# Decay rows in four buffers, one decay to a job, and N in the jobs behind the query projection of a gated DeltaNet layer

## The chip, the cores and the metric

The program runs on the 8 cores of one Trainium2 chip. Each core has five engines that run side by side and meet only at semaphores: TensorE (matmuls), VectorE, ScalarE, GpSimd and SyncE, whose queue here issues every DMA. In the views they are PE (PEld for its weight loads), DVE, ACT, POOL and SP. The metric is the device time of the slowest core in microseconds; less is better. About 1% is what a measurement of this kernel can tell from no change.

## What is computed

One layer of a hybrid decoder (1024 tokens, width 1024): adaLN and RMSNorm, one input projection, a gated DeltaNet mixer with 8 heads (keys of 128, values of 256), gate, output projection, residual, final norm. Cut to what matters here:

```python
qkv = silu(causal_short_conv(h @ w_in, conv_w))      # 4 taps; q, k, v, then k and q are normalised
g = -exp(a_log) * softplus(a + dt_bias)              # per token and head
gc = cumsum(g)                                       # within a chunk
decay = exp(where(i >= j, gc[i] - gc[j], -inf))
A = strict_lower((beta * k) @ k.T * decay)           # the kernel's N
u, w = solve(I + A, ...)                             # triangular, per chunk
# a scan over the chunks carries the state S
```

The kernel uses chunks of 128 tokens, 8 per head. A core computes the output of its own 128 tokens, from the tokens up to them.

## The kernel before, in words

Heads are worked in two groups of four. The input projection is cut into 56 jobs, 28 to a group (`JOBS`). For each head there are three: the keys of the first 512 tokens (k, half 0), of the second (k, half 1), and the queries of the last chunk (q, 132 columns instead of 512). Jobs 0 to 11 are these for heads 0 to 3 and jobs 12 to 27 the values; jobs 28 to 39 are those of heads 4 to 7, and 40 to 55 their values. Each job is 24 matmuls in split fp32 (high and low part). ScalarE evacuates its bank (`evacuate`: a copy and the last tap), VectorE adds three taps (`conv`), ScalarE computes tanh and VectorE finishes SiLU (`silu`, L1133, the SiLU pass). Two banks alternate, so job n starts when job n - 2 is evacuated: TensorE waits for `evacuated` at n - 1.

Beside the jobs run side works, put into lists by hand: `SIDES[n]` is what every engine does in its step n, in the order of `_RANK`. Step n of ScalarE is: split a weight tile (`split_hi`) that is due before, evacuate job n - 1, split a tile that is due beside, then the side works with tanh of job n - 1 among them. Step n of VectorE holds the taps and SiLU pass of job n - 1. The side works that matter:

- gram (h, half): TensorE, in the middle of a job, multiplies k by its transpose for four chunks (L669). It needs the SiLU pass of that key half. VectorE then takes the squares of its diagonal (L1157), GpSimd turns them into reciprocal norms, and VectorE makes tables of them (norm).
- decay (h, half): a row of summed g for four chunks comes from DRAM, broadcast to 128 partitions (`load_row`, L429, 256 KB as the profile counts it). ScalarE makes four Relu against each token's own sum (L895) and one Exp (L903). GpSimd multiplies the last chunk by a mask (`dec7`).
- n (h, half): VectorE multiplies the Gram product, a scale and the decay into N (L1169). SP stores it (`store_n`) and loads it again as blocks of 32 (`load_blocks`). A Gram bank comes free with it: the Gram product of event e waits for the N of event e - 4.
- invert: VectorE inverts the blocks of all four heads of a group, from job 14 (or 42) on.

Events are numbered e = 2h + half. The steps of the decays and of N stand in two tables by group, `DECAY_SLOTS` and `N_SLOTS`. In group 0 there are two decays in steps 5, 7 and 9; in group 1 there is one in each of its steps 2, 3, 5, 6, 8, 9, 11 and 12. In ScalarE's step with decays, tanh is put first already:

```python
if "decay" in kinds and "tables" not in kinds:
    first = 0
```

The rows land in two buffers in `scratch`, Relu writes in place, and Exp writes into two other buffers in `pm`. A row is loaded when the Exp two events before is done, and Exp waits for the N two events before and for `dec7`. SP issues everything in one order: for each job its weight tile (which waits until the tile two before is split), then the DMAs of its side works in the order of the list. A `store_n` there holds whatever stands behind it until N is made.

Of the kernel before, what the change touches and what calls it, by code (L numbers as in the profile page):

```python
# [7 lines left out]
ALU = mybir.AluOpType  # L8
ACT = mybir.ActivationFunctionType
# [22 lines left out]
HCH = NCH // 2  # L32
GROUPS = 2
GH = HEADS // GROUPS
# [34 lines left out]

DECAY_SLOTS = ((5, 5, 7, 7, 9, 9, 11, 12), (2, 3, 5, 6, 8, 9, 11, 12))
N_SLOTS = ((6, 8, 10, 13), (4, 7, 10, 13))
MERGE_SLOTS = ((22, 22), (23, 23))
CHAIN_SLOTS = (24, 24, 25, 25, 26, 26, 27, 27)
SIDES = [[] for _ in range(len(JOBS) + 2)]
# [82 lines left out]
def build(nc, x, x_own, valid, c, ada_mod, ada_gate, mod_rows, gate_row, w_all, w_ba, conv_w, a_log, dt_bias,  # L159
          head_norm_w, final_norm_w, out):  # L160
    ctx = ExitStack()
    with ctx:  # L162
# [3 lines left out]
        def sem(name):  # L166
            return ctx.enter_context(nc.semaphore(name))
# [16 lines left out]
        pm = sb("pm", [P, 2, NCH, 64])  # L184
        scratch = sb("scratch", [P, 2, NCH, P])
        dec7 = sb("dec7", [P, GH, P])
# [4 lines left out]
        upto = sb("upto", [P, P])  # L191
# [27 lines left out]


        ap, kt = scratch[:, 0, 0:GH, :], scratch[:, 0, GH:, :]
        gc_row = [scratch[:, 1, n * HCH:(n + 1) * HCH, :] for n in range(2)]
        gc_rows = v01[0:HEADS * NCH, 0, 0, 0:P]
        from_mid = v01[:, 0, HCH, 0:P]
        decays = [pm[:, n].rearrange("p c w -> p (c w)").rearrange("p (c t) -> p c t", c=HCH) for n in range(2)]
        o_junk = ap[:, 0:2, :].rearrange("p a t -> p (a t)")
        blk_v = blk[:, :, :].rearrange("p s (i j) -> p s i j", i=BLK)
        blk_yt, blk_y = blk_v[:, 0], blk_v[:, 1]
# [105 lines left out]
        raw_in = [sem(f"raw_in{i}") for i in range(2)]  # L334
        x_in = [sem(f"x_in{i}") for i in range(NCH)]
        ada_in = [sem(f"ada_in{i}") for i in range(6)]
        row_in = [sem(f"row_in{i}") for i in range(2)]
        t_in = [sem(f"t_in{i}") for i in range(GH)]
        u_in = [sem(f"u_in{i}") for i in range(GH)]
        gate_in = [sem(f"gate_in{i}") for i in range(4)]  # L340
# [2 lines left out]
        def wait(eng, name, value):  # L343
            if value > 0:
                eng.wait_ge(S[name], value)
# [40 lines left out]
        def _(sp):  # L386
# [32 lines left out]
            def load_row(e):  # L419
                h, half = divmod(e, 2)  # L420
                if e == 0:
                    sp.wait_ge(S["gc_rows_out"], 1)
                    sp.dma_start(gc_dram, gc_rows).then_inc(S["gc_stored"], 16)
                    sp.wait_ge(S["gc_stored"], 16)
                wait(sp, "decay_exp", e - 1)
                wait(sp, "merge_d", 2 * GH * (h // GH))
                at = (h * NCH + half * HCH) * P
                row = bass.AP(gc_dram.tensor, at, [[0, P], [P, HCH], [1, P]])
                sp.dma_start(gc_row[e % 2], row).then_inc(row_in[e % 2], 16)  # L429

            def store_n(h, half):
                sp.wait_ge(S["n_done"], 2 * h + half + 1)
# [43 lines left out]
            for n, (kind, h, m, s) in enumerate(JOBS):  # L476
                for side in SIDES[n]:
                    if side[0] == "invert" and side[2] == 0:
                        load_blocks(GH * side[1] + GH - 1)
                if s == 0 and TILE[n] + 2 < OUT_TILE:  # L480
                    load_tile(TILE[n] + 2)
                elif kind == "v" and s == 1 and TILE[n] + 3 < OUT_TILE:
                    load_tile(TILE[n] + 3)
                for side in SIDES[n]:
                    if side[0] == "n":
                        if side[2] == 0 and side[1] % GH > 0:
                            load_blocks(side[1] - 1)
                        store_n(side[1], side[2])
                    elif side[0] == "exponents":
                        load_row(2 * GH * side[1])  # L490
                    elif side[0] == "decay" and (2 * side[1] + side[2] + 1) % (2 * GH) > 0:
                        load_row(2 * side[1] + side[2] + 1)
                    elif side[0] == "spread":
                        g, pair = side[1:]
                        if pair == 0:
                            sp.wait_ge(S["base_done"], g + 1)
                            for r, (b, stored) in enumerate(((blk_y, "t_stored"), (blk_yt, "u_stored"))):
                                sp.dma_start(t_dram[g, r], b.rearrange("p i j -> p (i j)")).then_inc(S[stored], 16)
                        for spread in (spread_t, spread_u):
                            for i in range(2):  # L500
                                spread(GH * g + 2 * pair + i)
# [334 lines left out]
        def _(act):  # L836
            go = nc.scalar.activation
# [51 lines left out]

            def decay_exp(h, half):  # L890
                e = 2 * h + half
                act.wait_ge(row_in[e % 2], 16 * (e // 2 + 1))
                act.wait_ge(S["pos_gc_out"], 1)
                for c in range(HCH):
                    p = go(gc_row[half][:, c, :], gc_row[half][:, c, :], ACT.Relu, scale=-1.0,  # L895
                           bias=pos_gc[:, h, half * HCH + c:half * HCH + c + 1])
                p.then_inc(S["row_clamped"], 1)
                act.wait_ge(S["row_clamped"], e + 1)
                wait(act, "n_done", e - 1)
                wait(act, "dec7_done", h)  # L900
                if e == 2 * GH:
                    wait(act, "merge_d", 2 * GH)
                go(decays[half], gc_row[half], ACT.Exp, scale=-1.0).then_inc(S["decay_exp"], 1)  # L903

            def queries(g, part):
                if part == 0:
# [200 lines left out]
        def _(dve):  # L1107
            stt = nc.vector.scalar_tensor_tensor
            tt = nc.vector.tensor_tensor
# [51 lines left out]
            def make_n(h, half):  # L1161
                e = 2 * h + half
                dve.wait_ge(S["decay_exp"], e + 1)
                dve.wait_ge(S["k_scalar"], 4 * h + 3)
                if h >= GH:
                    dve.wait_ge(S["o_done"], 1 + (h % GH) // 2)
                for c in range(HCH):
                    j = half * HCH + c
                    i = stt(out=nv[:, h % GH, j, :], in0=bank[GRAM_BANK[e % 4]][:, c * P:(c + 1) * P], scalar=s_tab[:, h, j:j + 1],  # L1169
                            in1=decays[half][:, c, :], op0=ALU.mult, op1=ALU.mult)  # L1170
                i.then_inc(S["n_done"], 1)

            STEPS = 2 * (BLK - 1) + 2
# [310 lines left out]
        def _(pool):  # L1484
# [40 lines left out]
            def mask_decay(h, half):  # L1525
                if half == 1:
                    pool.wait_ge(S["decay_exp"], 2 * h + 2)
                    if h >= GH:
                        pool.wait_ge(S["a_out"], 1)
                    tt(dec7[:, h % GH, :], decays[1][:, HCH - 1, :], upto[:, :], ALU.mult).then_inc(S["dec7_done"], 1)  # L1530

            def power_o(n):
                h = O_ORDER[n]
# [33 lines left out]
            def zero_u(h):  # L1567
                if h % GH < 2:
                    pool.wait_ge(S["q_back"], h // GH + 1)
                    pool.wait_ge(S["decay_exp"], 2 * GH * (h // GH + 1))  # L1570
                    wait(pool, "o_out", GH * (h // GH))
                else:
                    pool.wait_ge(S["t_stored"], 16 * (h // GH + 1))
                    pool.wait_ge(S["u_stored"], 16 * (h // GH + 1))
                nc.gpsimd.memset(u_fin(h), 0.0).then_inc(S["u_zero"], 1)
# [108 lines left out]
```

## Time and profile before

| | |
|---|---|
| median of 3 runs | 592.83 us (592.41 to 596.97) |
| profiled execution | 593.19 us |
| its span on the slowest core (core 4) | 591.5 us |
| spans of the eight cores | 581.8 to 591.5 us |
| busy share of the span: PE, PEld | 89%, 72% |
| DVE, ACT, POOL | 61%, 51%, 34% |
| busy time of Gram products' line (L669) on PE | 19.8 us in 128 instructions |
| Relu and Exp of the decays (L895, L903) on ACT | 20.3 and 10.1 us |
| N (L1169) on DVE | 17.3 us in 64 instructions |

A timeline row gives start, duration, engine, line, operation, target and sources, and a count where rows are merged; in brackets stand the idle time of the engine just before and what ended it. Instructions overlap by some 0.1 us on ScalarE and VectorE, so what one of them costs its engine is the distance to the next start. Matmul ends are modelled.

### The profile page before, as it was taken

To read this page: it belongs to the slowest core of one execution; us is meant where nothing else is said; L and a number is where in the kernel's file an instruction comes from. 1 tells how busy PE (TensorE), PEld (TensorE's weight loads), DVE (VectorE), ACT (ScalarE), POOL (GpSimd) and SP (SyncE) were. 2 spreads that over 40 slices of the span, in tenths; PEclk is the share of its full clock that TensorE was granted. 3 is DMA by queue.
4 is the path that set the end of the run, shared out by engine and by line. 5 is a ranking of instruction groups with operands and counts; after the bars stand their busy time and mean duration, and the time that the engine had idled before them with its cause. 6 is when DMAs were issued, how large, how long until landed. Compare 5 with 4: busy or idle time off the path is not lost. (4 is left out here: it accounts for less than half of the span.)

```text
span 591.5 us, 10503 instructions; the slowest of 8 cores (581.8 to 591.5 us)
## 1 busy us (share of the span) xinstructions
PE 528.1 (89%) x3910; PEld 426.1 (72%) x3910; DVE 358.1 (61%) x821; ACT 301.4 (51%) x641; POOL 204.0 (34%) x252
## 2 busy tenths in 40 slices
PE   0489999669999899999999999999989999998892
PEld 0357778558787777788888887878777788876671
DVE  0533766654899855444344567789986543437664
ACT  4534555555755533455454456675554345548550
POOL 2345635535200530404053465560054040402640
PEclk9989899896999999999999999999999999999898
DMA  8992143455222342202031335542234212217860
GB/s 234 330 330 90 37 109 88 114 103 150 80 72 91 132 91 83 67 5 72 1 107 37 73 97 152 126 124 72 84 139 96 79 57 86 72 60 259 287 213 36
DMA packets 51587, 67.07 MB, mean 113 GB/s; under 512 B 28560, under 2 KB 37200, under 8 KB 50512
## 3 DMA queue, kind: packets, MB, share of 16 engines
q1 hardware_dynamic: 51536, 66.40, 38.1%
q8 instruction: 31, 0.51, 0.3%
q14 instruction: 20, 0.16, 0.1%
HBM read 59.54 MB, written 6.85 MB: 112 GB/s over the span
## 5 line engine op out<-in xcount | busy, mean ns | idle before, releaser
L1515 POOL TENSOR_TENSOR w_lo<-w_raw,w_hi 128x256 fp32r<-128x256 f32 x144 | 120.4, 867 | 243.3 <-ACT w_hi L843 243.3
L536 PE MATMUL bank<-h_hi,w_hi 128*128 128x512 f32 (+1 forms) x432 | 167.7, 394 | 3.8 <-ACT kc L864 2.7
L536 PE MATMUL bank<-h_lo,w_hi 128*128 128x512 f32 (+1 forms) x432 | 165.9, 390 | 0.0
L536 PE MATMUL bank<-h_hi,w_lo 128*128 128x512 f32 (+1 forms) x432 | 112.0, 388 | 0.0
L536 PEld LDWEIGHTS bank<-h_hi,w_hi 128*128 128x128 f32 x432 | 83.4, 193 | 21.7 <-issue 6.2
L1122 DVE SCALAR_TENSOR_TENSOR cvv<-pre,cw,cvv 128x512 f32<-128x512 f32 x96 | 78.7, 820 | 26.7 <-ACT cvv L864 25.4
L536 PEld LDWEIGHTS bank<-h_lo,w_hi 128*128 128x128 f32 x432 | 83.5, 193 | 11.7
L536 PEld LDWEIGHTS bank<-h_hi,w_lo 128*128 128x128 f32 x432 | 76.2, 193 | 14.0 <-ACT tx L937 0.8
L843 ACT ACTIVATE w_hi<-w_raw 128x1024 fp32r<-128x1024 f32 x48 | 50.7, 1056 | 35.7 <-PE bank L536 24.6
L1122 DVE SCALAR_TENSOR_TENSOR kc<-pre,cw,kc 128x512 f32<-128x512 f32 x48 | 43.7, 911 | 23.5 <-ACT kc L864 22.7
L856 ACT ACTIVATE pre<-bank 128x512 f32<-128x512 f32 x48 | 28.2, 588 | 24.5 <-PE bank L536 23.5
L870 ACT ACTIVATE cvv<-cvv 128x512 f32<-128x512 f32 x32 | 20.2, 631 | 30.2 <-DVE cvv L1122 29.9
L1266 DVE SCALAR_TENSOR_TENSOR qt<-qt,e_gl,bank 128x128 f32<-128x128 f32 x48 | 13.5, 343 | 27.4 <-PE bank L749 27.4
L669 PE MATMUL bank<-kc 128*128 128x128 f32 x128 | 19.8, 303 | 11.3 <-DVE kc L1133 11.3
L873 ACT ACTIVATE th<-kc 128x512 f32<-128x512 f32 x16 | 10.1, 630 | 38.3 <-DVE kc L1122 38.3
L886 ACT ACTIVATE nv<-bank,v_tab 128x128 f32<-128x128 f32 x64 | 18.3, 369 | 20.8 <-PE bank L643 15.2
L886 ACT ACTIVATE v<-bank,v_tab 128x128 f32<-128x128 f32 x64 | 18.4, 375 | 19.1 <-PE bank L643 19.1
L669 PEld LDWEIGHTS bank<-kc 128*128 128x128 f32 x128 | 17.5, 208 | 14.0 <-DVE kc L1133 13.5
L1209 DVE TENSOR_TENSOR blk<-blk,blk_tmp 128x31 f32<-128x31 f32 (+15 forms) x62 | 24.0, 387 | 2.1
L1556 POOL TENSOR_TENSOR h_lo<-blk,h_hi 128x512 fp32r<-128x512 f32 x15 | 19.1, 1293 | 16.6 <-ACT h_hi L979 16.6
L1206 DVE TENSOR_TENSOR blk_tmp<-blk 128x31 f32<-128x31 f32 (+15 forms) x62 | 23.6, 381 | 1.8 <-DMA blk<-n_dram 0.7
L643 PE MATMUL bank<-ident,cvv 128*128 128x128 f32 x128 | 19.2, 272 | 3.0 <-ACT v L886 3.0
(230 smaller groups left out, 900.3 us busy)
## 6 DMA issues: line engine op xcount, KB each, us to landing
w_raw<-in_w_all SPq DMA_DIRECT2D x56, 512.0 KB, 4.0
v<-in_ada_mod SPq DMA_DIRECT2D x4, 1024.0 KB, 17.3
scratch<-gc_dram SPq DMA_DIRECT2D x16, 256.0 KB, 5.2
n_dram<-nv SPq DMA_DIRECT2D x16, 256.0 KB, 2.7
blk<-in_w_all SPq DMA_DIRECT2D x8, 512.0 KB, 7.1
nv<-in_x SPq DMA_DIRECT2D x4, 512.0 KB, 7.7
tx<-in_x SPq DMA_DIRECT2D x4, 512.0 KB, 12.0
kc<-in_ada_mod SPq DMA_DIRECT2D x2, 1024.0 KB, 21.1
```

What stands on the lines that cost most here:

```text
L536: i = mm(bank[n % 2][:, 0:QCOLS] if kind == "q" else bank[n % 2][:, :], w[:, t % 2, k * P:(k + 1) * P], src[:, k, cols], start=(r == 0), s ...
L643: p = nc.tensor.transpose(bank[TURN][:, c * P:(c + 1) * P], src[:, c * P:(c + 1) * P], ident[:, :])
L669: p = mm(bank[GRAM_BANK[e % 4]][:, c * P:(c + 1) * P], k_c, k_c, start=True, stop=True)
L843: go(w_hi[:, n % 2, :], w_raw[:, n % 2, :], ACT.Copy).then_inc(S["w_hi_done"], 1)
L856: go(pre_q[:, :] if kind == "q" else pre[:, s, 3:3 + HALF], src, ACT.Copy)
L870: go(conv_to(n), conv_to(n), ACT.Silu).then_inc(S["silu_done"], 1)
L886: i = go(vt(h)[:, j, m * P:(m + 1) * P], bank[TURN][:, c * P:(c + 1) * P], ACT.Identity, scale=v_tab[:, h, j:j + 1])
L1122: i = stt(out=o, in0=src, scalar=cw[:, tap:tap + 1], in1=o, op0=ALU.mult, op1=ALU.add)
L1206: tt(tmp, blk_n[:, j:j + 1, j + 1:].rearrange("p o n -> p n o").to_broadcast([P, rows, cols]), blk_y[:, j:j + 1, 0:cols].to_broadcast([P, ...
L1209: tt(below, below, tmp, ALU.subtract).then_inc(S["base_step"], 1)
L1515: i = tt(w_lo[:, n % 2, j:j + 256], w_raw[:, n % 2, j:j + 256], w_hi[:, n % 2, j:j + 256].bitcast(F32), ALU.subtract)
L1556: tt(h_lo[:, k, cols], hf[n % 4], h_hi[:, k, cols].bitcast(F32), ALU.subtract).then_inc(S["h_lo_pool"], 1)
```

## The change

Rows, Relu and Exp share one buffer of four: two in `scratch`, two in `pm`, taken by e modulo 4. The row of event e then waits on SP for the N of event e - 4 and for the `dec7` of the head before the one at hand, and ScalarE's Exp waits for nothing but its own Relu. The first two rows of a group are loaded together at its start; of the others, the row e + 1 is still issued at the place of decay e. In group 0 the decays stand in steps 5 to 12, one in each. N moves to steps 7, 9, 12, 13 of group 0 and 6, 9, 12, 13 of group 1; before, it was 6, 8, 10, 13 and 4, 7, 10, 13. That tanh stands ahead of the decay is in the kernel before, and the diff has no line for it.

```diff
-DECAY_SLOTS = ((5, 5, 7, 7, 9, 9, 11, 12), (2, 3, 5, 6, 8, 9, 11, 12))
-N_SLOTS = ((6, 8, 10, 13), (4, 7, 10, 13))
+DECAY_SLOTS = ((5, 6, 7, 8, 9, 10, 11, 12), (2, 3, 5, 6, 8, 9, 11, 12))
+N_SLOTS = ((7, 9, 12, 13), (6, 9, 12, 13))
...
-        gc_row = [scratch[:, 1, n * HCH:(n + 1) * HCH, :] for n in range(2)]
+        decays = [scratch[:, 1, n * HCH:(n + 1) * HCH, :] for n in range(2)]
+        decays += [pm[:, n].rearrange("p c w -> p (c w)").rearrange("p (c t) -> p c t", c=HCH) for n in range(2)]
...
-        decays = [pm[:, n].rearrange("p c w -> p (c w)").rearrange("p (c t) -> p c t", c=HCH) for n in range(2)]
...
-        row_in = [sem(f"row_in{i}") for i in range(2)]
+        row_in = [sem(f"row_in{i}") for i in range(4)]
...
-                wait(sp, "decay_exp", e - 1)
+                wait(sp, "n_done", e - 3)
+                wait(sp, "dec7_done", h - 1)
...
-                sp.dma_start(gc_row[e % 2], row).then_inc(row_in[e % 2], 16)
+                sp.dma_start(decays[e % 4], row).then_inc(row_in[e % 4], 16)
...
                         load_row(2 * GH * side[1])
-                    elif side[0] == "decay" and (2 * side[1] + side[2] + 1) % (2 * GH) > 0:
+                        load_row(2 * GH * side[1] + 1)
+                    elif side[0] == "decay" and (2 * side[1] + side[2] + 1) % (2 * GH) > 1:
...
-                act.wait_ge(row_in[e % 2], 16 * (e // 2 + 1))
+                act.wait_ge(row_in[e % 4], 16 * (e // 4 + 1))
                 act.wait_ge(S["pos_gc_out"], 1)
                 for c in range(HCH):
-                    p = go(gc_row[half][:, c, :], gc_row[half][:, c, :], ACT.Relu, scale=-1.0,
+                    p = go(decays[e % 4][:, c, :], decays[e % 4][:, c, :], ACT.Relu, scale=-1.0,
                            bias=pos_gc[:, h, half * HCH + c:half * HCH + c + 1])
                 p.then_inc(S["row_clamped"], 1)
                 act.wait_ge(S["row_clamped"], e + 1)
-                wait(act, "n_done", e - 1)
-                wait(act, "dec7_done", h)
-                if e == 2 * GH:
-                    wait(act, "merge_d", 2 * GH)
-                go(decays[half], gc_row[half], ACT.Exp, scale=-1.0).then_inc(S["decay_exp"], 1)
+                go(decays[e % 4], decays[e % 4], ACT.Exp, scale=-1.0).then_inc(S["decay_exp"], 1)
...
-                            in1=decays[half][:, c, :], op0=ALU.mult, op1=ALU.mult)
+                            in1=decays[e % 4][:, c, :], op0=ALU.mult, op1=ALU.mult)
...
-                    tt(dec7[:, h % GH, :], decays[1][:, HCH - 1, :], upto[:, :], ALU.mult).then_inc(S["dec7_done"], 1)
+                    tt(dec7[:, h % GH, :], decays[(2 * h + 1) % 4][:, HCH - 1, :], upto[:, :], ALU.mult).then_inc(S["dec7_done"], 1)
...
-                    pool.wait_ge(S["decay_exp"], 2 * GH * (h // GH + 1))
+                    pool.wait_ge(S["n_done"], 2 * GH * (h // GH + 1))
```

## Rows read from the trace of the kernel before

**Rows 1.** Cores view: span and mean granted TensorE clock of each core.
```profile
core 0: 591.3 us, clock 0.972
...
core 4: 591.5 us, clock 0.975
```

**Rows 2.** Timeline of TensorE, core 4, group 0: Gram products, job starts, gate products.
```profile
94.88 1.16 PE L669 MATMUL bank<-kc 128*128 128x128 f32 x8 [0.62 <-DVE kc L1133]
...
106.67 1.16 PE L669 MATMUL bank<-kc 128*128 128x128 f32 x8 [1.15 <-DVE kc L1133]
...
111.30 0.53 PE L536 MATMUL bank<-h_hi,w_hi 128*128 128x512 f32 x1 [2.18 <-ACT kc L864]
...
117.22 1.16 PE L669 MATMUL bank<-kc 128*128 128x128 f32 x8 [1.31 <-DVE kc L1133]
...
133.12 2.08 PE L669 MATMUL bank<-kc 128*128 128x128 f32 x8 [4.44 <-DVE kc L1133]
...
142.53 1.05 PE L669 MATMUL bank<-kc 128*128 128x128 f32 x8
...
151.60 0.39 PE L553 MATMUL bank<-w_hi,h_hi 128*128 128x512 f32 x1
```

**Rows 3.** The same timeline on core 0: first Gram product and gate products.
```profile
93.63 1.16 PE L669 MATMUL bank<-kc 128*128 128x128 f32 x8 [0.62 <-DVE kc L1133]
...
149.10 0.39 PE L553 MATMUL bank<-w_hi,h_hi 128*128 128x512 f32 x1
```

**Rows 4.** Windows view: length; PE, PEld, DVE, ACT, POOL busy; clock; DMA; GB/s.
```profile
110.00:115.00 5.00, 3.70 (x9) 2.92 (x10) 3.65 (x6) 1.72 (x4) 3.68 (x4) 0.66 0.73 172
```

**Rows 5.** Timeline of TensorE, core 4, group 1: the same products, heads 5 to 7.
```profile
345.98 1.16 PE L669 MATMUL bank<-kc 128*128 128x128 f32 x8 [0.62 <-DVE kc L1133]
...
357.91 1.16 PE L669 MATMUL bank<-kc 128*128 128x128 f32 x8 [1.27 <-DVE kc L1133]
...
363.03 1.05 PE L669 MATMUL bank<-kc 128*128 128x128 f32 x8
...
374.24 1.16 PE L669 MATMUL bank<-kc 128*128 128x128 f32 x8 [0.69 <-DVE kc L1133]
...
388.43 0.39 PE L553 MATMUL bank<-w_hi,h_hi 128*128 128x512 f32 x1
```

**Rows 6.** Timeline of ScalarE, core 4: decays, a split, an evacuation, a wait.
```profile
94.00 1.26 ACT L895 ACTIVATE scratch<-scratch,pos_gc 128x128 f32<-128x128 f32 x4
...
95.83 1.27 ACT L895 ACTIVATE scratch<-scratch,pos_gc 128x128 f32<-128x128 f32 x4
...
109.15 1.04 ACT L843 ACTIVATE w_hi<-w_raw 128x1024 fp32r<-128x1024 f32 x1
110.09 0.58 ACT L856 ACTIVATE pre<-bank 128x512 f32<-128x512 f32 x1
...
124.06 1.28 ACT L895 ACTIVATE scratch<-scratch,pos_gc 128x128 f32<-128x128 f32 x4 [1.80 <-DMA scratch<-gc_dram]
```

**Rows 7.** Timeline of VectorE, core 4: convolutions and N.
```profile
90.20 3.23 DVE L1122 SCALAR_TENSOR_TENSOR kc<-pre,cw,kc 128x512 f32<-128x512 f32 x3 [2.73 <-ACT kc L864]
...
99.27 2.16 DVE L1169 SCALAR_TENSOR_TENSOR nv<-bank,s_tab,pm 128x128 f32<-128x128 f32 x8
...
127.09 0.75 DVE L1122 SCALAR_TENSOR_TENSOR kc<-pre,cw,kc 128x512 f32<-128x512 f32 x1 [5.50 <-ACT kc L864]
...
129.81 2.15 DVE L1169 SCALAR_TENSOR_TENSOR nv<-bank,s_tab,pm 128x128 f32<-128x128 f32 x8
...
151.34 2.15 DVE L1169 SCALAR_TENSOR_TENSOR nv<-bank,s_tab,pm 128x128 f32<-128x128 f32 x8
```

**Rows 8.** Row loads of L429: the one at 101.9, then landing of all 16.
```profile
L429 SPq DMA_DIRECT2D scratch<-gc_dram x1: 1203/1203/1203, 101.9 to 101.9; - x1
DMA to landing us min/median/max: 5.4/5.4/5.4
...
DMA to landing us min/median/max: 3.0/5.2/8.1
```

## What the trace before says of the change

> **What bounds the kernel now.** First the spans of the cores: cores 0 and 4 end last and within 0.2 us of each other, so both have to be followed [rows 1]. Then the timeline of TensorE on core 4. The page has it nearly always busy, so what a new order can win is TensorE's idle time, and the question is where that lies and who ends it. In the jobs of group 0 that carry the decays there are idle gaps of 0.62, 1.15, 2.18, 1.31 and 4.44 us, and each ends when VectorE or ScalarE delivers kc [rows 2]: four wait for the SiLU pass that a Gram product reads, the one of 2.18 for an evacuated bank. The reader is to see the distance too: from the Gram product of (1,1) at 94.88 to the gate products behind job 13 at 151.60 it is 56.7 us. The same jobs of group 1, whose decays already stand one to a job, take from 345.98 to 388.43, 42.5 us [rows 5]. So group 0 loses 14.3 us against an order that exists in the same kernel. Core 0 shows the stretch with 55.5 us [rows 3].
>
> Part of the loss is the clock. Behind the gap of 2.18 us the mean granted clock of 110 to 115 us is 0.66, a mix of the two levels 2.4 and 1.2 GHz [rows 4]. Behind the gap of 4.44 the Gram product takes 2.08 us where the others take 1.05 to 1.16, and from it to the next Gram product it is 9.41 us, against 5.12 in group 1 [rows 2, 5]: 4.3 us for the lower level.
>
> ScalarE's timeline tells why the gaps are there. tanh already stands ahead of the decays in this kernel, so that phrase of the change has nothing to bring. Then come two decays back to back, 94.00 and 95.83, 1.83 us each, and only then the next split and evacuation [rows 6]. In job 8's step that puts the evacuation at 110.09, and TensorE starts job 9 at 111.30. In job 9's step the second decay also waits 1.80 us for its row (124.06). VectorE then runs norm and both N between the convolution at 127.09 and the SiLU pass [rows 7]: N takes 2.1 us, and the Gram product at 133.12 waits for all of it.
>
> **The change, part by part.** I walk core 4 through the new order. Durations: a decay 1.83, tanh 0.55 (the convolution ends at 93.43, the decay starts at 94.00), a split 0.95, an evacuation 1.2 (110.09 to TensorE's start at 111.30), for a q job 0.5 as an estimate from its quarter of columns [rows 2, 6, 7]; a convolution of a first half 2.25 and the norm 0.47 (127.09 to N at 129.81 is both), of a second half 3.2, N of a head 2.1; tanh and SiLU pass together 1.4 (93.43 to 94.88) [rows 2, 7]. For TensorE: half a k job 2.73, a whole one 5.46, a Gram product 0.95 to the next start (142.53 to 151.60 is their sum within 0.1), a q job 1.35 ahead of and 1.4 behind its Gram product (106.67 to the gap at 109.1) [rows 2].
>
> Heads 0 and 1. evacuate(5) no longer waits for decay (0,1), but evacuate(6) does, behind tanh(5): 97.8 + 1.8 = 99.6. So conv(6) runs 100.8 to 103.05, and between it and SiLU(6) now stand norm(1) and N(0), the latter until 105.6. SiLU ends at 106.3, the Gram product of (2,0) starts near 106.4 instead of 106.67: next to nothing won yet. But one decay less in step 7 means decay (1,0) at 103.65 to 105.5, split to 106.45, evacuate(7) done at 107.65 instead of 111.3. TensorE reaches job 9 at 106.4 + 0.95 + 1.4 = 108.8 and does not wait: the 2.18 goes, and the lower clock behind it. conv(7) ends at 110.9, SiLU(7) at 112.25, so the Gram product of (2,1) comes at 112.3 instead of 117.22, with some 0.8 idle: 4.9 won.
>
> Head 2. Decay (1,1) can start at 111.45. Its row is now queued on SP behind the two stores of N(0), which SP only issues when N is done: N ends at 105.6, the row goes 0.45 later (today 101.43 to 101.9) and lands 5.4 later, 111.45, just in time [rows 7, 8]. Then ScalarE runs without a break: decay to 113.3, evacuate(8) 113.8, split 114.75, tanh(8) 115.3, decay (2,0) 117.1, evacuate(9) 118.3, conv(9) 120.55. N(1) has run beside that line, 115.0 to 117.1. SiLU(9) ends at 122.0, and TensorE gets to the Gram product of (3,0) at 112.3 + 0.95 + 2.73 + 5.46 + 1.35 = 122.8. The 4.44 goes whole: norm alone stands between conv(9) and SiLU(9), and one decay instead of two ahead of evacuate(9).
>
> Head 3, where something is given back. Decay (2,1) could start at 121.15, but its row stands on SP behind the stores of N(1): 117.1 + 0.45 + 5.4 = 122.95, so 1.8 us of wait. Behind it in ScalarE's order stand split(8) and evacuate(10): 124.8, 125.75, 126.95. TensorE is through job 11 at 122.8 + 0.95 + 1.4 = 125.15 and waits 1.8. conv(10) ends at 130.15, SiLU(10) at 131.55: the Gram product of (3,1) comes at 131.6, not 142.53. That is **10.9 us** for group 0. TensorE's gap of 1.8 may lower the clock like that ahead of 111.30; the 1.9 us that it would then wait for SiLU(10) absorb this, as the wait at 117.22 did. Without the row's wait the same walk gives 12.7.
>
> The landing is the disputed cost: 16 rows took 3.0 to 8.1 us, half of them under 5.2, and the one that today stands right behind two N stores took 5.4 [rows 8]; I take that one. At 3.0 the wait vanishes, 12.7 us; at 8.1 both waits grow by 2.7, 5.5 us. The Trainium skill's "DMA: Bandwidth & Descriptors", section "Queues, rings and completion order", says that a transfer's semaphore increment lands only after every earlier write of that DMA engine; the rows agree, 5.4 behind stores against 3.0 at best. The same page's section "Anatomy of one DMA" has 2.0 us plus the bytes at 436 GB/s, fitted on another issuing path: an estimate of 2.6 us for 256 KB, by which the sum would be 12.7. No row here landed that fast.
>
> The other edits. Exp in place moves no work: the same 16 Exp into another tile. Its waits for N and dec7 leave ScalarE, where the Exp at the end of the decay from 94.00 was not held up (1.83 us is Relu and Exp alone), and go to SP, for buffers last read two heads earlier; so they are met when SP comes to them. zero_u waits for N of the group instead of the last Exp; it runs two jobs later, so nothing; if N were late it would cost that lateness. N(2) moves to job 12's step, where VectorE is free between conv(11) and conv(12). The end of the stretch: decays (3,0) and (3,1) put evacuate(12) at 137.55 and N(3) at 142.4, 1.7 us behind the gate products at 140.7; today N(3) ends at 153.5, 1.9 behind [rows 2, 7]. So the inversion starts no later behind TensorE than now, and what is won here shifts all that follows.
>
> Group 1. N leaves the jobs of the second k half, where it stands ahead of a late SiLU pass: the gaps of 1.27 (357.91) and 0.69 (374.24) go, but the next Gram product (363.03, without a wait today) then waits some 0.6, as those at 345.98 and 94.88 do [rows 2, 5]. Net 0.6 and 0.2: **0.8 us**; bounds 0 (N now makes the next norm late instead) and 2.0 (both gaps gone).
>
> Sum for core 4: 10.9 + 0.8 = 11.7, span 591.5 to 579.8. The new stretch is 94.88 to 140.7, 45.8 us; core 0 had 55.5, wins 9.7 + 0.8 = 10.5, goes from 591.3 to 580.8 and is the slowest [rows 1, 3]. The profiled execution took 593.2, 1.7 above its span: 582.5. The median of the runs is 0.4 below that execution: **582.2 us**.
>
> **Rivals.** (a) The rows land in time, nearer 3 than 5.4: ScalarE never stops and it is 1.8 better, 580.4. For it, half of the rows took under 5.2; against it, the stores ahead. This is also what the page's fixed cost plus bytes would make. (b) Rows late or clock low: both rows at 8.1 (587.7), or the gap ahead of job 12 costs the full 4.3 us that followed the 4.44 (586.5); together 592. For it: the decay at 124.06 does wait for its row, and today's worst gap did lower the clock for that long; against it, the gap of 2.18 did not. (c) What is won is given back on VectorE: N now stands in steps that also hold the squares, delays them and so the norms, and the Gram products still wait 2.1 us each, at two places of group 0 and three of group 1: 10.5 us, 592.7. Against it: by the walk SiLU(9) has 0.8 us to spare. (d) Slower: ScalarE stands at the decays (1,1) and (2,1) with evacuations behind it, so each us of later landing is paid twice. It turns when rows take over 5.4 + 10.6/2 = 10.7 us, and at 14 it is 599.4. The longest was 8.1, so this needs SP itself late, held ahead of the stores by an N that waits.
>
> **How the numbers follow.** Forecast 0.52, (a) 0.18, (b) 0.18, (c) 0.08, (d) 0.04. Low end: (a) and the 2.0 of group 1 give 579.2; with core 0 gaining as much as core 4, 578.5. High end: (b) with one of its causes, 587.5. About 1% is what a measurement of this kernel can tell from no change, so faster means under 586.9: forecast, (a) and two thirds of (b), 0.82; same the rest of (b) and (c), 0.14; slower (d), 0.04.
>
> **What would show it.** Right: no wait of TensorE for an evacuation ahead of job 9; the Gram product of (3,0) without a gap; a ScalarE wait for a row at decay (2,1), and the one long gap ahead of job 12 or at the Gram product of (3,1); some 46 us from the Gram product of (1,1) to the gate products. Wrong: a ScalarE wait for rows of more than 4 us; norms that arrive behind tanh; a gain in this stretch that the gate products of group 1 no longer show.

## The result, and the profile after

The changed kernel took 586.36 us (median of 4 runs, 582.48 to 587.97), the kernel before in the same runs 592.62. The ratio is 0.9854, 95% interval 0.9815 to 0.9894: 1.5% faster, 6.3 us where 10.6 were forecast, and inside the range. The profiled execution took 587.14 us. In some executions of any of these kernels the cores of a die run at a lower clock, and every ratio here leaves such executions out, as well as those over 1.5% above their kernel's fastest (587.49 and 588.89 us of rows_first below among them); cores 6 and 7 of the profile of after_again are left out for the lower clock. The slowest core is core 3, not core 0:

```profile
core 0: 581.7 us, clock 0.984
...
core 3: 585.4 us, clock 0.979
core 4: 583.2 us, clock 0.975
```

The prediction walked core 4, so that core is compared first. TensorE's timeline, group 0, with the rows that answer to [rows 2]; L671 is the Gram product, L538 a job's matmul, L555 a gate product:

```profile
93.92 1.16 PE L671 MATMUL bank<-kc 128*128 128x128 f32 x8 [0.62 <-DVE kc L1131]
...
105.42 1.16 PE L671 MATMUL bank<-kc 128*128 128x128 f32 x8 [0.88 <-DVE kc L1131]
...
111.39 1.16 PE L671 MATMUL bank<-kc 128*128 128x128 f32 x8 [0.68 <-DVE kc L1131]
...
122.20 1.16 PE L671 MATMUL bank<-kc 128*128 128x128 f32 x8 [0.16 <-DVE kc L1131]
...
128.57 0.79 PE L538 MATMUL bank<-h_hi,w_hi 128*128 128x512 f32 x1 [3.92 <-ACT kc L866]
129.16 0.63 PE L538 MATMUL bank<-h_lo,w_hi 128*128 128x512 f32 x1
...
133.86 1.33 PE L671 MATMUL bank<-kc 128*128 128x128 f32 x8
...
143.20 0.42 PE L555 MATMUL bank<-w_hi,h_hi 128*128 128x512 f32 x1
```

Read it against the walk, less 0.96 us, by which this core reached its first Gram product earlier. The walk has 105.44, 111.34 and 121.84 for the next three Gram products; measured are 105.42, 111.39 and 122.20. No wait for an evacuation stands ahead of job 9, and the gap of 4.44 is gone. Then it parts from the walk: job 12 starts at 128.57 instead of 125.99, the Gram product of (3,1) comes at 133.86 instead of 130.64, the gate products at 143.20 instead of 139.74. ScalarE's timeline on the same core, the decays (1,1) and (2,1) and what follows the second, says who is late:

```profile
111.61 1.28 ACT L897 ACTIVATE pm<-pm,pos_gc 128x128 f32<-128x128 f32 x4 [1.00 <-DMA pm<-gc_dram]
...
124.57 1.28 ACT L897 ACTIVATE scratch<-scratch,pos_gc 128x128 f32<-128x128 f32 x4 [3.15 <-DMA scratch<-gc_dram]
125.88 0.63 ACT L901 ACTIVATE scratch<-scratch 128x512 f32<-128x512 f32 x1
126.42 1.04 ACT L845 ACTIVATE w_hi<-w_raw 128x1024 fp32r<-128x1024 f32 x1
127.36 0.58 ACT L858 ACTIVATE pre<-bank 128x512 f32<-128x512 f32 x1
```

Both decays wait for their rows, 1.00 and 3.15 us where the walk had 0 and 1.8, and the evacuation for which job 12 waits stands behind the second. The windows view of the core (columns as in [rows 4]) shows what the gap does to the clock: 0.76 and 0.56 are mixes of 2.4 and 1.2 GHz, and the matmuls of job 12 take 0.63 us each where later ones take 0.39.

```profile
125.00:130.00 5.00, 1.43 (x3) 1.16 (x4) 1.41 (x2) 3.48 (x7) 2.92 (x4) 0.76 0.13 50
130.00:135.00 5.00, 5.00 (x19) 4.11 (x17) 3.54 (x12) 3.17 (x9) 1.21 (x2) 0.56 0.48 131
135.00:140.00 5.00, 5.00 (x24) 4.16 (x23) 4.72 (x23) 4.70 (x10) 4.21 (x7) 1.00 0.45 116
```

In group 1 the rows that answer to [rows 5] show the gap of 1.27 gone and 0.62 in its place at the next product:

```profile
339.43 1.16 PE L671 MATMUL bank<-kc 128*128 128x128 f32 x8 [0.62 <-DVE kc L1131]
349.91 1.10 PE L671 MATMUL bank<-kc 128*128 128x128 f32 x8
355.70 1.16 PE L671 MATMUL bank<-kc 128*128 128x128 f32 x8 [0.62 <-DVE kc L1131]
...
381.17 0.39 PE L555 MATMUL bank<-w_hi,h_hi 128*128 128x512 f32 x1
```

The whole span of core 4 by stages, in us, each the distance between starts in this timeline; the last column is the experiment rows_first_again below:

| stage of core 4 | before | forecast | after | rows first |
|---|---|---|---|---|
| start to the Gram product of (1,1) | 94.9 | 94.9 | 93.9 | 94.0 |
| from there to the gate products (the stretch) | 56.7 | 45.8 | 49.3 | 44.1 |
| to the Gram product of (5,1) | 194.4 | 194.4 | 196.2 | 194.7 |
| to the gate products of group 1 | 42.4 | 41.6 | 41.7 | 41.7 |
| to the last gate products | 142.2 | 142.2 | 143.0 | 142.3 |
| to the end | 60.9 | 60.9 | 59.1 | 60.3 |

The stretch missed by 3.5 us. 1.8 more were given back behind it: TensorE waits 1.80 us in the merges for blocks that come back from DRAM (`t_dram`). That the span of this core missed by no more than 3.4 is luck: 1.0 won ahead of the stretch and 1.8 at the end, which no step forecast, make up for the 1.8 and for 0.8 lost ahead of the last gate products. By cores the stretch is 47.8 to 50.0 us after, 52.8 to 56.7 before.

### The profile page after: what moved, and what is told of

Its sections match the earlier page's. It is cut to its first block and busy times, and to the rows that moved or that the text cites. A ratio compares the mean times of both kernels' runs of the same rounds, so it can differ in the third digit from the quotient of the medians.

```text
span 585.4 us, 10492 instructions; the slowest of 8 cores (579.2 to 585.4 us)
## 1 busy us (share of the span) xinstructions
PE 526.8 (90%) x3910; PEld 425.1 (73%) x3910; DVE 353.9 (60%) x821; ACT 301.1 (51%) x641; POOL 203.5 (35%) x252
## 5 line engine op out<-in xcount | busy, mean ns | idle before, releaser
L1513 POOL TENSOR_TENSOR w_lo<-w_raw,w_hi 128x256 fp32r<-128x256 f32 x144 | 118.6, 856 | 248.6 <-ACT w_hi L845 248.6
L538 PE MATMUL bank<-h_hi,w_hi 128*128 128x512 f32 (+1 forms) x432 | 166.7, 391 | 6.6 <-ACT kc L866 4.1
L538 PE MATMUL bank<-h_lo,w_hi 128*128 128x512 f32 (+1 forms) x432 | 165.3, 388 | 0.0
L538 PE MATMUL bank<-h_hi,w_lo 128*128 128x512 f32 (+1 forms) x432 | 111.5, 386 | 0.0
L538 PEld LDWEIGHTS bank<-h_hi,w_hi 128*128 128x128 f32 x432 | 82.9, 192 | 24.0 <-issue 7.7
L538 PEld LDWEIGHTS bank<-h_lo,w_hi 128*128 128x128 f32 x432 | 83.1, 192 | 11.6
L1120 DVE SCALAR_TENSOR_TENSOR cvv<-pre,cw,cvv 128x512 f32<-128x512 f32 x96 | 77.2, 805 | 22.2 <-ACT cvv L866 20.9
L538 PEld LDWEIGHTS bank<-h_hi,w_lo 128*128 128x128 f32 x432 | 75.6, 191 | 14.0 <-ACT tx L935 0.8
L875 ACT ACTIVATE th<-kc 128x512 f32<-128x512 f32 x16 | 10.1, 631 | 35.7 <-DVE kc L1120 35.7
L671 PE MATMUL bank<-kc 128*128 128x128 f32 x128 | 19.1, 294 | 5.2 <-DVE kc L1131 5.2
L671 PEld LDWEIGHTS bank<-kc 128*128 128x128 f32 x128 | 16.4, 200 | 8.6 <-DVE kc L1131 8.3
```

The source lines that it names most:

```text
L538: i = mm(bank[n % 2][:, 0:QCOLS] if kind == "q" else bank[n % 2][:, :], w[:, t % 2, k * P:(k + 1) * P], src[:, k, cols], start=(r == 0), s ...
L671: p = mm(bank[GRAM_BANK[e % 4]][:, c * P:(c + 1) * P], k_c, k_c, start=True, stop=True)
L1120: i = stt(out=o, in0=src, scalar=cw[:, tap:tap + 1], in1=o, op0=ALU.mult, op1=ALU.add)
L1513: i = tt(w_lo[:, n % 2, j:j + 256], w_raw[:, n % 2, j:j + 256], w_hi[:, n % 2, j:j + 256].bitcast(F32), ALU.subtract)
```

## The experiments

Three theories of the missing microseconds were set against each other. Q: the rows, queued on SP behind N's stores. S: ScalarE's own order. E: the end of the kernel, where all cores load the output weights at once. "Stretch" is the one of the table.

**Rows ahead of the stores.** rows_first, run twice:

```diff
+                for side in SIDES[n]:
+                    if side[0] == "decay" and (2 * side[1] + side[2] + 1) % (2 * GH) > 1:
+                        load_row(2 * side[1] + side[2] + 1)
                 for side in SIDES[n]:
                     if side[0] == "n":
...
-                    elif side[0] == "decay" and (2 * side[1] + side[2] + 1) % (2 * GH) > 1:
-                        load_row(2 * side[1] + side[2] + 1)
```

> The changed kernel, but SP issues a job's row load ahead of the block load and the two stores of N that stand in the same job. Theory Q (what group 0 still loses hangs on rows queued behind the stores of N): ScalarE's waits of 0.85 us at decay (1,1) and 3.36 us at decay (2,1) on core 3 go to nothing, with them TensorE's gap of 4.1 us ahead of job 12 and the half clock behind it; the stretch from the Gram product of (1,1) to the gate products falls from 48.5 to 50 us to 44 to 46 us and the time from 586.4 us to 582 to 583 us. Rival S (ScalarE's own order sets it: one decay ahead of each split and evacuation, whatever the rows do): the waits go, the gap ahead of job 12 stays above 2 us, stretch 47 us or more, time within 1.5 us of 586.4. Rival E (the end gives it back: all cores load the output weights at once): the stretch falls by 4 us, but the time by under 1.5 us, since the part behind the last gate products grows.

> The kernel with every row ahead of the stores of its job, once more, beside the changed kernel on one chip. Theory Q: stretch 44.1 us on every core, 0.968 to 0.975 of the kernel before, 6 to 9 us under the changed kernel: 5 us of it are the stretch, the rest that fewer cores lose time at the merges and at the end. If 578 to 581 us of the first run were its chip: the distance to the changed kernel is 3 to 5 us, the stretch alone.

> The changed kernel itself, on the chip and in the rounds of the three runs beside it, so that they can be set against it. Every theory: 0.98 to 0.99 of the kernel before, stretch 48 to 50 us, ScalarE's waits for rows 4 us in sum.

Ratios to the kernel before: 0.971 (0.9668 to 0.9751; the median over all six executions is 584.44 us beside 596.07), and in the second set 0.9756 (0.9718 to 0.9794) beside 0.9881 (0.9826 to 0.9935) for the changed kernel on the same chip. The medians there are 579.66 us for rows first and 594.13 for the kernel before. The stretch is 44.1 or 44.2 us on every core of both profiles. SP's queue on core 4 of rows_first_again (L430 a row, L390 a weight tile, L435 the stores of N, L441 the blocks):

```profile
103.86 1.41 SPq L435 DMA_DIRECT2D n_dram<-nv  x2
105.30 0.54 SPq L390 DMA_DIRECT2D w_raw<-in_w_all  x1
105.96 0.37 SPq L430 DMA_DIRECT2D scratch<-gc_dram  x1
109.50 0.33 SPq L390 DMA_DIRECT2D w_raw<-in_w_all  x1
109.94 0.38 SPq L430 DMA_DIRECT2D scratch<-gc_dram  x1
110.36 0.43 SPq L441 DMA_DIRECT2D blk<-n_dram  x1
115.18 1.41 SPq L435 DMA_DIRECT2D n_dram<-nv  x2
```

and the same stretch of SP in the changed kernel, core 4:

```profile
103.77 1.40 SPq L435 DMA_DIRECT2D n_dram<-nv  x2
105.21 0.54 SPq L430 DMA_DIRECT2D pm<-gc_dram  x1
...
116.21 1.41 SPq L435 DMA_DIRECT2D n_dram<-nv  x2
117.71 0.50 SPq L430 DMA_DIRECT2D scratch<-gc_dram  x1
118.31 0.39 SPq L430 DMA_DIRECT2D pm<-gc_dram  x1
118.75 0.44 SPq L390 DMA_DIRECT2D w_raw<-in_w_all  x1
```

The row of (2,1) goes out at 109.94 instead of 117.71. With that TensorE has no gap ahead of job 12 and the clock stays at 1.00; only the wait for the SiLU pass is left at the Gram product of (3,1):

```profile
121.95 1.10 PE L672 MATMUL bank<-kc 128*128 128x128 f32 x8
...
128.94 1.16 PE L672 MATMUL bank<-kc 128*128 128x128 f32 x8 [1.65 <-DVE kc L1132]
```

S falls: its gap of more than 2 us ahead of job 12 is not there, on any core of either profile. E falls too: the part behind the last gate products is 56.9 to 60.3 us in rows_first_again and 57.9 to 62.8 in the changed kernel's profile, and 56.3 to 60.9 before, so what is won is not eaten there.

**What one row costs.** The profile of after_again holds a comparison of its own. Of its cores 0 to 5, cores 2 to 5 got the row of (2,1) 4.4 to 5.0 us after its issue, cores 0 and 1 after 8.0 and 7.6. ScalarE's decay (2,1) on core 3 and on core 0:

```profile
119.65 1.28 ACT L897 ACTIVATE scratch<-scratch,pos_gc 128x128 f32<-128x128 f32 x4 [0.81 <-DMA scratch<-gc_dram]
```
```profile
127.29 1.28 ACT L897 ACTIVATE scratch<-scratch,pos_gc 128x128 f32<-128x128 f32 x4 [4.29 <-DMA scratch<-gc_dram]
```

and the clock of 130 to 135 us on the two, in the same order:

```profile
130.00:135.00 5.00, 5.00 (x23) 4.13 (x22) 4.76 (x22) 4.70 (x10) 4.12 (x7) 1.00 0.42 115
```
```profile
130.00:135.00 5.00, 3.71 (x9) 2.94 (x10) 3.13 (x3) 1.73 (x4) 3.68 (x4) 0.52 0.02 3
```

Core 3's stretch is 45.0 us, core 0's 50.3. Core 0 also waits 0.97 us at (1,1), core 3 not. So the same program takes the forecast's stretch (45.0 to 45.8 on cores 2 to 5) where the row of (2,1) lands within 5 us, and 5 us more where it takes 8. Core 5 runs nearly what the walk forecast from there: a gap of 1.62 us ahead of job 12, where the walk has 1.8, and 4.65 us from the start of job 12 to the Gram product of (3,1), the wait of 1.62 included. Its clock from 125 to 135 us is 1.00:

```profile
129.11 0.50 PE L538 MATMUL bank<-h_hi,w_hi 128*128 128x512 f32 x1 [1.62 <-ACT kc L866]
...
133.76 1.16 PE L671 MATMUL bank<-kc 128*128 128x128 f32 x8 [1.62 <-DVE kc L1131]
```

**Which row.** row5_first sends only the row of (2,1) ahead:

```diff
+                if n == 9:
+                    load_row(5)
...
-                    elif side[0] == "decay" and (2 * side[1] + side[2] + 1) % (2 * GH) > 1:
+                    elif side[0] == "decay" and (2 * side[1] + side[2] + 1) % (2 * GH) > 1 and n != 9:
```

> The changed kernel with one row alone ahead of the stores, that of decay (2,1) in job 9; the row of decay (1,1) stays behind the stores of N in job 7. If the row of (2,1) alone carries the loss, as the prediction's step for head 3 has it (the row of (1,1) just in time): ScalarE waits 0.5 to 1 us at (1,1) and not at (2,1), no gap ahead of job 12, stretch 44 to 45 us as with both rows ahead (44.1), time 577 to 580 us. If each row costs by itself: the wait at (1,1) delays evacuation 9 and the Gram products of head 3, stretch 46 to 47.5 us, time 580 to 583 us.

0.9764 (0.9684 to 0.9844), median 582.07 us, stretch 45.0 to 46.1. ScalarE still waits 1.7 us at (1,1) on core 0 and 0.8 on core 3, and no long gap stands ahead of job 12 (0.7 us on core 0). The row of (2,1) carries most of the loss, that of (1,1) the rest of 1 to 2 us.

**Why the rows land late.** row_alone keeps the queue empty behind the two rows:

```diff
-                        load_row(2 * side[1] + side[2] + 1)
+                        e = 2 * side[1] + side[2] + 1
+                        load_row(e)
+                        if n in (7, 9):
+                            sp.wait_ge(row_in[e % 4], 16 * (e // 4 + 1))
```

> The changed kernel, rows behind the stores as in it, but in jobs 7 and 9 SP issues nothing behind the row until it has landed (the next rows and weight tiles go out some 4 us later). Theory F (what follows in the queue slows the row: in the kernel before the row that landed in 5.4 us had nothing behind it for 4 us, here a tile of 512 KB and the next rows follow within 2 us): the two rows land in 5 to 5.6 us, ScalarE waits under 0.3 us at (1,1) and 1.5 to 2 us at (2,1), stretch 46 to 47.5 us. Rival A (the stores ahead of it set the landing): 6.5 to 7.5 us as before, same waits of 0.9 and 3 us, stretch 48.5 to 50 us. In both a weight tile that goes out 4 us later may be missed by its split; then a new wait of ScalarE for w_raw shows.

In job 7 the row lands in 3.7 to 5.6 us. With the changed kernel's order in that job it took 6.1 to 7.3 in row5_first on the same chip, 5.4 to 7.0 in the changed kernel's first profile, and 4.5 to 6.8 in after_again. In job 9 the row lands in 3.7 to 8.1: there the weight tile that was held back and the blocks now travel with the stores of N, which themselves took up to 6.5 us instead of 2.4 to 3.0. Stretch 44.7 to 49.6, ratio 0.9819 (0.9757 to 0.9881), and the new wait for w_raw shows (0.9 us on core 0, 1.7 on core 3). So what follows in the queue does delay the first row. For the second this run decides nothing, since the edit shifts other transfers into its way; and in after_again the second row landed in 4.4 to 5.0 us on four cores with the usual queue behind it. What stands ahead may count too: with the rows first, the row of (2,0) goes out 0.6 us behind a weight tile, nothing follows for 3.5 us, and it still lands in 5.8 to 7.4 us in rows_first and 3.8 to 7.2 in rows_first_again. No run took that tile away.

**One part alone.** buffers_only, decay_old and n_old take parts of the change back:

```diff
-DECAY_SLOTS = ((5, 6, 7, 8, 9, 10, 11, 12), (2, 3, 5, 6, 8, 9, 11, 12))
-N_SLOTS = ((7, 9, 12, 13), (6, 9, 12, 13))
+DECAY_SLOTS = ((5, 5, 7, 7, 9, 9, 11, 12), (2, 3, 5, 6, 8, 9, 11, 12))   # buffers_only, decay_old
+N_SLOTS = ((6, 8, 10, 13), (4, 7, 10, 13))                               # buffers_only, n_old
```

> The changed kernel with the slots of the decays and of N as they were before: four row buffers with Exp in place are all that is left of the change. Theory Q, S and the prediction alike: buffers move no work, two decays still stand ahead of each evacuation; the gaps of 2 us ahead of job 9 and of 4 us at the Gram product of (3,0) stay, stretch 53 to 56 us, time 591 to 593 us. Rival B (it is the earlier rows, or Exp without its waits, that bring the gain): stretch 50 us or less, time 586 to 588 us.

> The changed kernel with group 0's decays back in pairs (jobs 5, 7, 9, then 11 and 12), N where the change puts it. If one decay to a job is what matters: TensorE waits again for evacuations ahead of jobs 9 and 11 (2 us each), stretch 51 to 54 us, time 589 to 592 us. If it is N's move that matters (N no longer between convolution and SiLU pass of jobs 9): the wait of 4 us at the Gram product of (3,0) goes even so, stretch 49 to 50 us, time within 1.5 us of 586.4.

> The changed kernel with N back in the jobs in which it stood before (6, 8, 10, 13 and 4, 7, 10, 13), one decay to a job. N of a head then stands in the very job of its second decay, and VectorE waits there for ScalarE with the next SiLU pass behind it. If N's move is needed for the gain: Gram products wait 2 to 4 us in each head of group 0, stretch 52 to 56 us, time 590 to 595 us. If the decays' places alone bring it: stretch 49 to 50 us; group 1 then takes 42.4 us from the Gram product of (5,1) to its gate products instead of 41.8, time 587 us.

| kernel | ratio to before | stretch |
|---|---|---|
| four buffers alone | 1.007 (1.0034 to 1.0106) | 56.3 to 59.1 |
| buffers and N moved | 1.0088 (1.0055 to 1.0122) | 62.3 to 66.3 |
| buffers and one decay to a job | 1.007 (1.0038 to 1.0102) | 57.0 to 60.1 |
| all of it | 0.9854 (0.9815 to 0.9894) | 47.8 to 50.0 |

Each partial version loses, and more than either expectation had. SP of core 1 in buffers_only, where ScalarE waits longer than in the kernel before:

```profile
100.13 1.40 SPq L435 DMA_DIRECT2D n_dram<-nv  x2
101.57 1.24 SPq L430 DMA_DIRECT2D pm<-gc_dram  x1
102.93 0.36 SPq L430 DMA_DIRECT2D scratch<-gc_dram  x1
103.33 0.43 SPq L390 DMA_DIRECT2D w_raw<-in_w_all  x1
```

and SP of core 1 in the kernel before (the row of L429 counted twice is two issues, the second at the end of those 5.69 us):

```profile
100.02 1.40 SPq L434 DMA_DIRECT2D n_dram<-nv  x2
101.46 5.69 SPq L429 DMA_DIRECT2D scratch<-gc_dram  x2
107.20 0.43 SPq L390 DMA_DIRECT2D w_raw<-in_w_all  x1
```

Before, the wait for an Exp kept the second row 5 us away, and the first landed in 5.5 us on this core. With four buffers the second row and a tile follow within 2 us, and the first lands in 8.0; on all cores 3.8 to 5.6 before, 5.8 to 8.0 with the buffers (two profiles from different sets of runs, so part of this may be the chip). ScalarE then waits 2.70 us at (1,1) and TensorE 4.76 ahead of job 9. In the two others the rows are late by place: with N in job 7 and both decays of head 1 there too, ScalarE on core 4 waits 6.5 and 5.7 us for rows that SP could not issue ahead of N; with N in the job of its own decay the waits for rows on core 4 sum to 10.1 us.

**The buffers, and N of head 2.** two_buffers is the kernel before with new slots, four_buffers the changed one with the same slots:

```diff
+DECAY_SLOTS = ((5, 6, 7, 8, 9, 10, 11, 12), (2, 3, 5, 6, 8, 9, 11, 12))
+N_SLOTS = ((7, 9, 11, 13), (4, 7, 10, 13))
```

> The kernel before with the new slots alone: one decay in each job of group 0 and N of group 0 in jobs 7, 9, 11 and 13 (N of head 2 can't go to job 12 here: with two tiles for the decays the Exp of (3,0) in job 11 waits for it). Two row buffers and two decay tiles as before. By the prediction the buffers bring nothing as long as the places are the same: stretch and time within 1 us of the run with four buffers and these slots. If Exp's waits for N bind: ScalarE waits for N of head 2 ahead of the Exp of (3,0), evacuation 12 is late by 2 to 3 us, stretch 2 to 3 us longer than with four buffers.

> The changed kernel with N of head 2 in job 11 instead of 12 and N of group 1 where it was (jobs 4, 7, 10, 13 of the group). The partner of the run with two buffers; between them lie only the buffers. Against the changed kernel itself: group 1 takes 42.4 us from the Gram product of (5,1) to the gate products instead of 41.8; in group 0 N of head 2 stands in a job whose q convolution is short, stretch 48 to 50 us as in the changed kernel; time 586 to 588 us. If N of head 2 is what has to leave job 11: a wait of TensorE for the SiLU pass of job 11 or at the Gram product of (3,1), stretch 51 us or more.

0.9975 (0.9939 to 1.0011) and 0.9988 (0.996 to 1.0016): with these slots there is no difference between two buffers and four that can be measured. Nor do two buffers keep the next row away here, though SP still waits for an Exp. SP of core 0 in two_buffers, behind the stores of N(0), with the next row going out at 106.65:

```profile
105.58 0.54 SPq L429 DMA_DIRECT2D scratch<-gc_dram  x1
106.16 0.44 SPq L390 DMA_DIRECT2D w_raw<-in_w_all  x1
```

The row of (1,1) lands in 6.0 to 7.2 us there. One decay to a job is enough to bring a tile and the next row close behind it. But both kernels have lost the gain, and all that four_buffers has against the changed kernel is N of head 2 in job 11 instead of 12, and N of group 1 where it was. On SP of core 3 in four_buffers the last row of the group now stands behind N's stores:

```profile
133.87 1.40 SPq L435 DMA_DIRECT2D n_dram<-nv  x2
135.37 0.49 SPq L430 DMA_DIRECT2D pm<-gc_dram  x1
```

In the changed kernel it went out at 120.23 on that core. The decay (3,1) waits 5.16 us for it, the weight split behind is late, TensorE waits 4.1 us for that split, and the way to the Gram product of (5,1) grows to 198 us and more on the four cores of the first die. Two further runs part the two edits:

```diff
+N_SLOTS = ((7, 9, 11, 13), (6, 9, 12, 13))   # rows_first_n11, on rows_first
+N_SLOTS = ((7, 9, 12, 13), (4, 7, 10, 13))   # n_old_g1, on the changed kernel
```

> The kernel with the rows ahead of the stores, and N of head 2 back in job 11. With the rows behind the stores, N of head 2 in job 11 (and group 1 as before) cost all of the gain: 594.1 us. Theory Q (the place of N matters only because its stores stand ahead of a row): the row of (3,1) goes out ahead of the stores, stretch 44 to 45.5 us, time within 2 us of the kernel with rows first. Rival V (VectorE's 2.1 us for N ahead of the SiLU pass of job 11 matter by themselves): a wait at the Gram product of (3,1) or later, stretch 46 to 48 us, time 3 us or more above it.

> The changed kernel with N of group 1 where it was before (jobs 4, 7, 10, 13 of the group). By the prediction's sum: 42.4 us from the Gram product of (5,1) to the gate products of group 1 instead of 41.8, 0.7 us in time, which the runs can't tell. If rows of group 1 behind the stores matter too: single cores show 45 us and more there, with a ScalarE wait for a row, and the time is 2 to 4 us above the changed kernel.

rows_first_n11: 0.98 (0.9758 to 0.9843), 582.46 us, 2.8 above rows first, stretch 45.4 on four cores and 47.0 to 48.2 on four. That lies between Q and V: with the rows ahead, job 11 still costs 2.8 us, and V's sign is there, the wait at the Gram product of (3,1), which grows from 1.6 to 2.9 us. How much the late row adds to this can only be estimated, as no run has job 11 alone with the rows behind the stores: 0.9988 for both edits less 0.9887 for group 1's is some 6 us, give or take 4, so the share of the late row stays open. n_old_g1: 0.9887 (0.982 to 0.9954), in time not to be told from the changed kernel. In the profile group 1 takes 42.4 to 47.2 us, against 41.7 to 42.5: the 0.7 of the sum on core 7, 42.4, and up to 5 us more on others. On cores 0 and 5, the longest with 47.2 and 47.1, a Gram product waits 2.3 and 2.2 us, and the clock of the ten microseconds around it (363 to 373 and 360 to 370) falls to 0.79 and 0.78.

## Why the prediction came out as it did

**Head 0 to the Gram product of (3,0): as walked.** Three Gram products within 0.4 us, no wait ahead of job 9, the 4.44 gone. That half of the sum stands.

**Where it failed: the row's landing.** The step is "and lands 5.4 later, 111.45, just in time", with the 1.8 us of wait that follow from the same figure for (2,1). Measured on core 4 are 6.4 and 6.8 us, so the mechanism was right and the term too small. It adds up as the prediction's rival (d) says, later landing being paid at both decays: the first row is 1.0 late, so evacuation, convolution and N(1) are 1.0 late, the stores and the next row with them (117.71 against 116.59), and that row takes 1.4 longer. The decay (2,1) starts 2.6 late (124.57 against 121.99), and so does job 12. At the lower clock job 12 then needs 5.29 us to the Gram product instead of 4.65 with the wait that was to absorb it, and to the gates 9.34 instead of 9.1: 2.6 + 0.6 + 0.3 = 3.5, the whole miss.

The 5.4 came from a row with the queue behind it to itself [rows 8]. The change itself ends that: the new slots put a weight tile 0.6 us behind the row of (1,1) and the next row 1.2 us behind it, and the buffers do not matter for it, as two_buffers shows. With the old slots the buffers alone bring the next row near (buffers_only). row_alone shows what this costs the row of (1,1). For the row of (2,1), which carries most of the miss, the cause of 6.8 instead of 5.4 stays open: behind the same queue it took 4.4 to 8.0 us on six cores of after_again.

What the prediction read into the stores ahead is not what the trace shows. The Trainium skill ("DMA: Bandwidth & Descriptors", "Queues, rings and completion order") has a semaphore increment land only after every earlier write of that DMA engine. The last store of N(0) on core 4 landed 2.4 us after its issue, at 107.2, and the row at 111.6, so those writes were done long before; in the kernel before they were done at 104.8, and its row of 5.4 landed at 107.3. The stores cost the rows their place in SP's order, as they wait for N; that they slow the row itself, no run shows.

**The walk without the row's wait** gave 12.7 us, a stretch of 56.7 - 12.7 = 44.0 us. rows_first has 44.1 on core 4. That is rival (a) in this stretch, brought about by another queue order and not by rows that land faster. Its time of 580.4 stands beside the median of 579.66, but on another chip: against the kernel before there, rows_first_again won 14.5 us where (a) has 12.4.

**The gap ahead of job 12** was to be absorbed at either clock. With 0.8 and 1.62 us (cores 3 and 5 of after_again) the clock stays at 1.00, so nothing has to be absorbed, and core 5 has the forecast's 45.8. With 3.9 it falls, and the wait absorbs all but 0.6 us of it: 5.29 against 4.65. So what came is rival (b), rows late and clock low, with both causes at less than their prices. The prediction's own sign of being wrong, "a ScalarE wait for rows of more than 4 us", was met by the sum of the waits at (1,1) and (2,1) on seven of eight cores (4.15 us on core 4), though by no single one of them.

**"What is won here shifts all that follows"** holds on cores 0 to 5 of after_again (193.5 to 193.7 us to the Gram product of (5,1), as in the kernel before), not in the first profile: core 4 gives back 1.85 us, 1.80 of it the one wait for `t_dram`. Over eight cores the mean is 194.9 against 193.8 before. N(3) and the inversion are on time on core 4, where VectorE does not wait for its blocks; on cores 3 and 7 it waits 3.1 and 3.5 us for them. What the remaining cores lost there was not followed.

**Core 0 as the slowest, at 580.8:** it took 581.7, so that the forecast was 0.9 off for the core that it named and 4.6 for the slowest. Core 3 came last by its end, 62.8 us behind the last gate products where the kernel before had 56.3. An output weight lands late there (ScalarE, L850), the normalisation with it, and TensorE waits (L763):

```profile
540.65 1.06 ACT L850 ACTIVATE h_hi<-blk 128x1024 fp32r<-128x1024 f32 x1 [2.07 <-DMA blk<-in_w_all]
```
```profile
544.42 1.19 PE L763 MATMUL bank<-nv,tx 128*128 128x256 f32 x2 [3.34 <-DVE o_raw L1368]
```

Such ends of 60 us and more are there before the change too (cores 0 and 4). That the change makes them likelier was not shown, and no run set out to part it from chance. Two sums of the prediction are off by little: 580.8 + 1.7 - 0.4 is 582.1, and its low end comes to 578.2.

**Group 1:** 0.8 forecast, 0.7 measured on core 4, and 3.5 on core 0, which took 45.2 us before. **Buffers and Exp in place:** no work moved, right with the same slots (two_buffers, four_buffers); but "met when SP comes to them" left out that with the old slots SP then comes to the next row too early. And their worth, room for N of head 2 behind the last row load, was not in the sum.

## What to carry to other kernels

A load that the next step needs should not stand in the issue order behind a store that waits for something computed: here issuing the rows first was worth about as much again as the change (0.9756 beside 0.9881). Before a landing time is taken from a trace, look at what stood next to that transfer in the queue, whether the change brings another one closer, and how far the same transfer spreads over the cores. Where one engine's order, a queue's order and the clock hang together, parts of a change don't add: the partial versions here lost 0.7 to 0.9% or won nothing that can be measured, and the whole won 1.5%.

## What was not expected of the hardware

The same load of 256 KB at the same place of the same program landed in 4.4 to 5.0 us on some cores and in 7.6 to 8.0 on others of one execution (after_again), and in 6.8 to 7.7 on all eight of the changed kernel's first profile. Neighbouring cores went together in after_again (8.0 and 7.6 on cores 0 and 1, 5.0 and 4.5 on 2 and 3, 4.4 and 4.5 on 4 and 5). What decides this was not found.

A short wait at the merges can cost far more than its length. On core 2 of buffers_only TensorE waited 2.07 us for `t_dram`, on core 1 of rows_first 1.39, and both lost 13 us up to the Gram product of (5,1) (207.3 and 206.7 us). The windows view of core 1 of rows_first, with the clock at 1.2 GHz throughout:

```profile
210.00:230.00 20.00, 20.00 (x188) 14.36 (x186) 7.65 (x14) 3.68 (x10) 2.54 (x4) 0.50 0.26 66
```

and of its core 0, which did not wait, at 2.4 GHz:

```profile
210.00:230.00 20.00, 20.00 (x303) 14.92 (x301) 10.57 (x19) 6.00 (x15) 0.70 (x2) 1.00 0.28 66
```

Core 4 of the changed kernel waited 1.80 us at the same place and kept 1.00. The wait alone does not decide it.
